# First mixer: the convolution as products of 32 channels by 4 shifted taps on column groups, and the short levels of linear attention as 32x32 blocks

### Which function is being tuned?

```python
def gla_mixer(q, k, v, gate_lr, out_gate, w_gate, b_gate, norm_g):
    # S_t = diag(alpha_t) S_{t-1} + k_t v_t^T ;  o_t = q_t S_t;  4 heads, DK 32, DV 64
    log_a = jax.nn.log_sigmoid((gate_lr @ w_gate + b_gate).astype(f32)) / GLA_GATE_TAU
...
        b = jnp.cumsum(gi, axis=2)
        diff = b[:, :, :, None, :] - b[:, :, None, :, :]
        decay = jnp.exp(jnp.where(causal[:, :, None], diff, -jnp.inf))
        scores = jnp.einsum('bhik,bhjk,bhijk->bhij', qi, ki, decay)
        o = o_inter + jnp.einsum('bhij,bhjv->bhiv', scores, vi)
...
    o = rms_norm(o, norm_g).reshape(B, S, H * DV)
    o = o * jax.nn.silu(out_gate.astype(f32))

def conv_mixer(u, w, b, gn_g, gn_b):      # 256 channels, 31 taps, causal
    a, gt = jnp.split(u, 2, axis=-1)
    z = a * jax.nn.sigmoid(gt)
    zp = jnp.pad(z, ((0, 0), (CONV_WIDTH - 1, 0), (0, 0)))
    y = lax.conv_general_dilated(zp, w[:, None, :].astype(dt), (1,), 'VALID',
                                 dimension_numbers=('NWC', 'WIO', 'NWC'),
                                 feature_group_count=CONV_CH) + b
...
    return jax.nn.silu(yn).astype(dt)     # yn: y normed over groups of 64 channels

def diff_attention(q, k, v, ...):         # 4 heads, two 256x256 causal score maps each
    a = p[:, :, 0] - lam * p[:, :, 1]
    return jnp.einsum('bhqk,bhkv->bhqv', a.astype(vh.dtype), vh)
```

### Which lines change?

The convolution becomes 64 TensorE products. SyncE copies the convolution's input, SBUF to SBUF, in 16 DMAs into tiles of 32 channels by 4 shifts (128 rows), and VectorE builds all weights in one operation: for each group of 32 channels and each 4 taps a 128x32 block of four diagonals. Eight such products add up for one group (32 taps, the last one zero), and the four groups of a channel tile write to the four column groups of 32 PSUM partitions. The diagonals on ScalarE and the multiply-adds on VectorE are gone; ScalarE adds the bias when it copies the result out. In linear attention, the distances 16 to 1 and the diagonal are formed for all four heads as 192 products of 32x32 blocks along the diagonal, masked by one operation and summed by six; the distances 128, 64 and 32 are 28 plain products (`far`), which ScalarE copies into their places of a tile that GpSimd has cleared. The order of the work after chunk E is changed too: norms of the first two parts earlier, weight splits, probabilities, values and pieces of the output projection in another interleaving. The tap weights and one shift tile use buffers that the second block's modulation needs later, so the load of `c` starts later. Removed bodies, which stand in the kernel above, and plain changes of order on VectorE behind the first norm are left out.

```diff
-        v["mk"], v["stt"], v["glr"] = sc(16, [128, 8, 128]), sc(20, [128, 2, 3, 128]), sc(23, [16, 256])
-        v["dg"], v["zT"] = self.view(gf, 1024, [128, 8, 128]), self.view(gf, 2048, [128, 2, 288])
+        v["mk"], v["glr"] = sc(16, [128, 4, 2, 192]), sc(23, [16, 256])
+        v["stt"], v["zT"] = self.view(gf, 192, [128, 4, 3, 128]), self.view(gf, 2048, [128, 2, 288])
+        v["tapw"] = self.adaw.rearrange("p a (g k c) -> p (a g) k c", g=4, k=8)
+        v["shift"] = [sc(16, [128, 3, 2, 284])[:, g] for g in range(3)] + [self.view(self.crow, 0, [128, 2, 284])]
...
-    TAPS = [(ct, k) for ct in range(2) for k in range(19)]
-    LATE_TAPS = [(ct, k) for k in range(19, 31) for ct in range(2)]
...
-        def taps(a, b):
...
-        def cross(h):
...
-        def levels(h, blk):
...
-        def linear(h):
...
+        def taps(ct):
+            if ct == 0:
+                pe.wait_ge(self.s_shift, 256)
+                pe.wait_ge(*V("tapw"))
+            for k in range(8):
+                for g in range(4):
+                    mm = pe.matmul(ps[32 * g:32 * g + 32, 4 + ct, 0:256], v["tapw"][:, 4 * ct + g, k, :],
+                                   v["shift"][g][:, ct, 4 * k:4 * k + 256], start=k == 0, stop=k == 7)
+            mm.then_inc(*P.done("tap", ct))
+        def near():
+            pe.wait_ge(*V("ke", 1))
+            for blk in range(2):
+                for l in range(6):
+                    for b in range(4):
+                        c = slice(128 * blk + 32 * b, 128 * blk + 32 * b + 32)
+                        for h in range(4):
+                            hp = slice(32 * h, 32 * h + 32)
+                            a, z = (ke[hp, l + 3, c], qe[hp, l + 3, c]) if l < 5 else (qk[hp, 1, c], qk[hp, 0, c])
+                            at = 192 * blk + 32 * l
+                            mm = pe.matmul(ps[32 * b:32 * b + 32, h, at:at + 32], a, z, start=True, stop=True)
+            mm.then_inc(*P.done("near"))
+        def far():
+            pe.wait_ge(*V("gm"))
+            heads = [slice(32 * h, 32 * h + 32) for h in range(4)]
+            for h, hp in enumerate(heads):
+                pe.matmul(ps[:, h, 0:128], ke[hp, 0, 0:128], qe[hp, 0, 128:256], start=True, stop=True)
+            for blk in range(2):
+                for h, hp in enumerate(heads):
+                    c = 128 * blk
+                    pe.matmul(ps[0:64, h, 128 + 64 * blk:192 + 64 * blk], ke[hp, 1, c:c + 64], qe[hp, 1, c + 64:c + 128],
+                              start=True, stop=True)
+            for blk in range(2):
+                for b in (0, 64):
+                    for h, hp in enumerate(heads):
+                        c = 128 * blk + b
+                        mm = pe.matmul(ps[b:b + 32, h, 256 + 32 * blk:288 + 32 * blk], ke[hp, 2, c:c + 32], qe[hp, 2, c + 32:c + 64],
+                                       start=True, stop=True)
+            mm.then_inc(*P.done("far"))
+        def linear():
+            pe.wait_ge(*A("far"))
+            pe.wait_ge(*V("ls"))
+            for h in range(4):
+                c, o, w = INC["C"][0] + 64 * h, ps[:, 4, :].rearrange("p (t h d) -> p t h d", t=2, h=4)[:, :, h], stt[:, h]
+                pe.matmul(o[:, 0], w[:, 0, :], pj[:, 0, c:c + 64], start=True, stop=True)
+                pe.matmul(o[:, 1], w[:, 2, :], pj[:, 0, c:c + 64], start=True, stop=False)
+                mm = pe.matmul(o[:, 1], w[:, 1, :], pj[:, 1, c:c + 64], start=False, stop=True)
+            mm.then_inc(*P.done("ov"))
...
-        taps(0, 10)
         chunk("C", 1, 0)
-        taps(10, 20)
         chunk("C", 1, 1)
-        taps(20, 30)
+        taps(0)
         chunk("D", 0, 0, A("pj", M0, "C"))
-        cross(0)
-        levels(0, 0)
-        taps(30, 32)
+        taps(1)
         chunk("D", 0, 1, V("pj", M0, "C"))
-        levels(0, 1)
-        taps(32, 34)
+        near()
         chunk("D", 1, 0)
-        levels(1, 0)
-        taps(34, 36)
         chunk("D", 1, 1)
-        linear(0)
-        levels(1, 1)
-        taps(36, 38)
+        far()
         chunk("E", 0, 0, A("pj", M0, "D", 0))
-        cross(1)
-        levels(2, 0)
-        chunk("E", 0, 1, A("pj", M0, "D"))
-        linear(1)
-        levels(2, 1)
-        chunk("E", 1, 0)
-        cross(2)
-        levels(3, 0)
-        chunk("E", 1, 1)
-        pe.wait_ge(*V("yf"))
+        pe.wait_ge(*A("yf", 1))
         for t in range(2):
             for ct in range(2):
                 tr = pe.transpose(ps[:, 5, (2 * t + ct) * 128:(2 * t + ct) * 128 + 128], v["yf"][:, ct, 128 * t:128 * t + 128], ident)
         tr.then_inc(*P.done("yT"))
-        linear(2)
-        levels(3, 1)
+        chunk("E", 0, 1, A("pj", M0, "D"))
+        linear()
+        chunk("E", 1, 0)
+        chunk("E", 1, 1)
         chunk("F", 0, 0, A("pj", M0, "E", 0))
-        cross(3)
         chunk("F", 0, 1, A("pj", M0, "E"))
-        linear(3)
         turn_pair(0)
         chunk("F", 1, 0)
         scores(0)
         turn_pair(1)
         chunk("F", 1, 1)
+        scores(1)
         turn_pair(2)
-        scores(1)
-        turn_pair(3)
         turned_probs(0)
-        values(0)
         turn_mix(0)
         scores(2)
+        values(0)
         out(0, range(0, 4), 0, A("pj", M0, "F"))
+        turn_mix(1)
         turned_probs(1)
-        turn_mix(1)
+        out(1, range(0, 4), 0, V("pj", M0, "F"))
+        turn_pair(3)
         values(1)
+        turned_probs(2)
         scores(3)
-        out(1, range(0, 4), 0, V("pj", M0, "F"))
-        turned_probs(2)
+        out(0, range(0, 4), 1, A("pc", M0, 2))
+        values(2)
         turn_head(0)
-        values(2)
-        out(0, range(0, 4), 1, A("pc", M0, 2))
+        out(1, range(0, 4), 1)
         turned_probs(3)
         turn_head(1)
         values(3)
         turn_head(2)
         out(1, range(4, 6), 0)
         out(0, range(6, 7), 0)
+        out(1, range(6, 7), 0)
         turn_head(3)
-        out(1, range(6, 7), 0)
         for c in range(2):
             out(c, range(7, 8), 0)
-        out(1, range(0, 4), 1)
         out(0, range(4, 8), 1)
         self.norm_pe(pe, MOE, 0)
         out(1, range(4, 8), 1)
             sp.dma_start(self.x[:, t, :], xs[:, t, :]).then_inc(self.s_x[t], 16)
...
+            if n == 2:
+                sp.wait_ge(*self.A("zT"))
+                for k in range(4):
+                    for g in range(4):
+                        sp.dma_start(v["shift"][g][32 * k:32 * k + 32], v["zT"][32 * g:32 * g + 32, :, k:k + 284])\
+                            .then_inc(self.s_shift, 16)
...
+        pool.memset(self.m0_tiles()["stt"], 0.0).then_inc(*G.done("blank"))
...
-        def taps(a, b):
...
-        def cross(h):
...
-        def linear(h):
...
+        def conv(ct):
+            act.wait_ge(*P("tap", ct))
+            act.activation(v["yf"][:, ct, :], ps[:, 4 + ct, 0:256], ACT.Identity, scale=1.0,
+                           bias=self.col("convb")[:, ct:ct + 1]).then_inc(*A.done("yf", ct))
+        def far():
+            stt, src = v["stt"], ps[:, 0:4, :]
+            act.wait_ge(*P("far"))
+            act.wait_ge(*G("blank"))
+            act.activation(stt[:, :, 2, :], src[:, :, 0:128], ACT.Copy)
+            act.activation(stt[0:64, :, 0:2, 64:128], src[0:64, :, 128:256].rearrange("p h (k c) -> p h k c", k=2), ACT.Copy)
+            for b in (0, 64):
+                ins = act.activation(stt[b:b + 32, :, 0:2, b + 32:b + 64],
+                                     src[b:b + 32, :, 256:320].rearrange("p h (k c) -> p h k c", k=2), ACT.Copy)
+            ins.then_inc(*A.done("far"))
+        def linear():
+            act.wait_ge(*P("ov"))
+            act.activation(v["o"], ps[:, 4, :].rearrange("p (t h d) -> p t h d", t=2, h=4), ACT.Copy).then_inc(*A.done("o"))
...
-        taps(0, 10)
+        self.split_act(act, 6)
-        taps(10, 20)
-        self.split_act(act, 6)
-        taps(20, 30)
-        taps(30, 34)
-        cross(0)
-        taps(34, 38)
+        conv(0)
+        conv(1)
+        act.dma_start(self.crow, self.io["c"].to_broadcast([128, D])).then_inc(self.s_c, 16)
+        far()
-        linear(0)
+        act.wait_ge(*P("yT"))
+        act.activation(self.mix[:, :, 256:512], ps[:, 5, :].rearrange("p (t c) -> p t c", t=2), ACT.Copy).then_inc(*A.done("y"))
+        linear()
-        cross(1)
-        linear(1)
+        chunk("E")
-        chunk("E")
-        cross(2)
-        act.wait_ge(*P("yT"))
-        act.activation(self.mix[:, :, 256:512], ps[:, 5, :].rearrange("p (t c) -> p t c", t=2), ACT.Copy).then_inc(*A.done("y"))
-        linear(2)
-        cross(3)
-        linear(3)
+        act.wait_ge(*V("yn"))
+        act.activation(v["y"], v["y"], ACT.Silu).then_inc(*A.done("m2"))
+        exps(0)
+        turned_pair(1)
+        self.split_act(act, 13)
-        act.wait_ge(*V("yn"))
-        act.activation(v["y"], v["y"], ACT.Silu).then_inc(*A.done("m2"))
-        turned_pair(1)
-        exps(0)
-        turned_pair(3)
+        exps(1)
-        exps(1)
```

(208 more changed lines are left out.)

7 lines of the change are left out of this document (removed).

### Where does the old version spend its time?

One profiled execution on the slowest core, in us unless ns is written; L12 is line 12 of the kernel. 1 busy time (PEld: TensorE's weight loads), 2 busy tenths in 40 slices (PEclk: granted clock), 3 DMA queues, 4 the chain that ended last, 5 costly groups with the idle time before them and its releaser, 6 DMA issues. The chain is left out here.

```text
span 1462.3 us, 20537 instructions
## 1 busy us (share of the span) xinstructions
PE 1418.6 (97%) x8168; PEld 1220.2 (83%) x8168; DVE 1153.3 (79%) x1615; ACT 780.5 (53%) x1117; POOL 38.1 (3%) x47
## 2 busy tenths in 40 slices
PE   8998999999999999999999999999999999999997
PEld 6886888998888888788788888888888787888886
DVE  6797788899789888776778987889888676777643
ACT  7546555764555544646565543655535655555541
POOL 0021000000000000100000000000000100000000
PEclk9999999999999999999999999999999999999999
DMA  9123376998568778433357869578686441476450
GB/s 357 58 88 114 123 255 253 370 373 312 188 259 323 281 294 299 173 119 142 116 197 287 320 248 334 217 310 323 239 326 234 163 141 62 145 298 220 173 187 29
DMA packets 57150, 327.18 MB, mean 224 GB/s; under 512 B 6608, under 2 KB 7120, under 8 KB 27600
## 3 DMA queue, kind: packets, MB, share of 16 engines
q1 hardware_dynamic: 55440, 322.76, 59.1%
q10 hardware_dynamic: 1616, 3.12, 0.6%
HBM read 324.80 MB, written 1.05 MB: 223 GB/s over the span
## 5 line engine op out<-in xcount | busy, mean ns | idle before, releaser
L341 DVE TENSOR_TENSOR wlo<-raw,whi 128x2048 fp32r<-128x2048 f32 (+2 forms) x236 | 533.6, 2265 | 83.7 <-ACT whi L334 82.5
L334 ACT ACTIVATE whi<-raw 128x2048 fp32r<-128x2048 f32 (+2 forms) x236 | 446.0, 1895 | 134.7 <-PE ps L1619 88.2
L1371 PE MATMUL ps<-hreg_r,whi 128*128 128x512 f32 x1504 | 359.4, 391 | 0.7 <-DVE mix L1554 0.5
L1371 PEld LDWEIGHTS ps<-hreg_r,whi 128*128 128x128 f32 x1504 | 276.7, 188 | 54.8 <-DVE mix L1554 0.7
L382 DVE CUSTOM_DVE_ANT_0 adaw<-adaw,crow,colp 128x1024 f32<-128x1024 f32 x144 | 182.6, 1280 | 33.6 <-DMA adaw<-in_wada 33.5
L1380 PEld LDWEIGHTS ps<-hreg_r,wlo 128*128 128x128 f32 x1504 | 192.5, 191 | 7.0
L1380 PE MATMUL ps<-hreg_r,wlo 128*128 128x256 f32 x1504 | 195.6, 283 | 0.0
L1548 ACT ACTIVATE mix<-ps 128x512 f32<-128x512 f32 x93 | 55.6, 598 | 219.6 <-PE ps L1380 216.9
L1611 PE MATMUL ps<-whi,ireg_r 128*128 128x512 f32 x416 | 129.3, 392 | 0.0
L1615 PE MATMUL ps<-wlo,ireg_r 128*128 128x512 f32 x416 | 128.3, 389 | 0.0
L1619 PE MATMUL ps<-whi,ireg_r 128*128 128x512 f32 x416 | 128.1, 389 | 0.0
(11 more groups left out here) (420 smaller groups left out, 1823.8 us busy)
## 6 DMA issues: line engine op xcount, KB each, us to landing
raw<-in_wu SPq DMA_DIRECT2D x182, 1024.0 KB, 5.7
adaw<-in_wada SPq DMA_DIRECT2D x144, 512.0 KB, 5.1
raw<-in_wx SPq DMA_DIRECT2D x48, 1024.0 KB, 5.5
raw<-in_wu SPq DMA_DIRECT2D x4, 568.0 KB, 5.2
raw<-in_wu SPq DMA_DIRECT2D x2, 544.0 KB, 5.7
x<-in_x SPq DMA_DIRECT2D x2, 512.0 KB, 4.3
out<-hreg SPq DMA_DIRECT2D x2, 512.0 KB, 2.7
crow<-in_c ACTq DMA_DIRECT2D x1, 512.0 KB, 8.2
```

The lines of the kernel that those rows point to most:

```text
L334: act.activation(self.whi[:, m, 0:width], self.raw[:, n % NRAW, 0:width], ACT.Copy).then_inc(*self.A.done("hi", n))
L341: dve.tensor_tensor(self.wlo[:, m, 0:width], self.raw[:, n % NRAW, 0:width], self.whi[:, m, 0:width].bitcast(F32), ALU.subtract).then_inc( ...
L1371: pe.matmul(self.ps[:, b, :], self.whi[:, m, c:c + 128], self.hboth[:, kt], start=kt == 0, stop=False)
```

### What were the times without the change?

| | |
|---|---|
| time before, median of 3 runs | 1465.98 us (1465.02 to 1466.62) |
| the profiled execution: time, span | 1464.26 us, 1462.3 us |
| busy PE / weight load / DVE / ACT / POOL | 1418.6 (97%) / 1220.2 (83%) / 1153.3 (79%) / 780.5 (53%) / 38.1 us (3%) |
| instructions | 20537, of them 8168 matmul records |
| DMA | 327.18 MB, mean 224 GB/s over the span |
| granted TensorE clock, mean | 0.995 |

### What happened to the run time?

New time over old: 1.0057, so slower.

The changed kernel takes 1475.72 us (median of 4 runs, 1473.70 to 1476.73) against 1466.3 us (median of 4 runs of the kernel before, one more than in the table above); the ratio is 1.0057, 95% interval 1.0039 to 1.0074: 0.57% slower, where 0.8% faster was forecast. The profiled execution has a span of 1474.6 us (before 1462.3), PE busy 1406.8 us (before 1418.6) and a mean granted clock of 0.987.

What follows compares the result with a forecast made beforehand. The prediction took TensorE to bound the kernel where the change acts, VectorE following closely. An 11 us gain on TensorE plus about 3 us of gap and slow clock, less 2 us, made 12 us less: 1454 us, between 1440 and 1468 us.

Steps and rivals of the forecast that it cites:

- the 2 us that it gave back for waits and weaker cover: Loss of 2 us for new waits on shift copies and mask, and weaker cover at the output projection's end.
- The products: On TensorE, new taps (10 us), 192 blocks (12 us) and far products (3 us): 25 us replace 36 us.
- the strongest way to the other side: Column groups don't overlap, small blocks cost half a level product: 58 us for 36, about 1488 us; slower had chance 0.14.
- TensorE bounds the front, so an 11 us saving there is a gain of 11 us less 2 us for new waits: TensorE's windows are full up to 110 us, so its 11 us saving counts, less 2 us given back.
- VectorE is freed, so the attention chain starts earlier and some 3 us of the gap and the slow clock close: VectorE loses 24 multiply-adds and eight mask trees; about 3 us of TensorE's 3.86 us gap and slow clock close.
- The end of the mixer: Weaker cover at the end of the output projection, priced within the 2 us given back.
- What the mixer gains reaches the end: Later stages keep TensorE full, so the mixer's gain, 12 us in all, was expected to reach the end.

### Why was the prediction wrong?

The main cause of the slowdown is the new order of the work behind chunk F, which the forecast priced only with a part of the 2 us that it gave back for waits and weaker cover. From the first attention transposes to the first product of the experts (the tail) the kernel before takes 53.8 us and the changed one 66.5 us, with the same TensorE products. With all new products kept and only this order put back, that stretch took 55.6 us and the kernel 1465.56 us, 0.9994 of the time before (0.9984 to 1.0003), where the changed kernel has 1.0057 (1.0039 to 1.0074). The forecast took 11 us off TensorE ahead of that stretch and 3 us off the gap in it, and gave back 2 us.

- **The products.** The forecast let 25 us replace 36.2 us on TensorE, with 10 us for the taps. This was right in direction and too small: the taps took 10.2 us, the 192 blocks 3.9 us of work where 12 us were estimated, the far products 1.4 us where it had 3. That the taps fit the 10 us is chance: nearly half of them ran at the lower clock, and at full clock four abreast take 0.22 us a pass, 7 us for the 32 passes. The estimate for the blocks scaled a full product's price by its columns and left out that blocks on different row and column groups run abreast: a record of a block lasts 201 ns on average, and 149 of them fit into 1.45 us. The Trainium skill (TensorEngine Tiling (Array Packing), Tiling Modes) states that different tiles can load weights and multiply in parallel; this trace agrees, with four tap products on four column groups starting within 0.02 us. So the strongest way to the other side, that column groups don't overlap, did not come about: the kernel became slower in another way.
- **TensorE bounds the front, so an 11 us saving there is a gain of 11 us less 2 us for new waits.** This step failed. TensorE had been full there, from the transposes of the convolution's input to the first attention transposes (73.9 us of 73.9). With 16.5 us less to do, it waits 12.8 us: 4.3 us for the shift copies, which the change itself brought in, 3.4 us in two holes inside the new blocks, and 5.1 us for the scaled keys. With lower clock behind these waits, the front is 3.1 us shorter. The keys are a chain that had been covered: TensorE came to the transposes 7.9 us earlier than before (99.06 against 106.95 us), but VectorE scaled the first keys only 0.75 us earlier. VectorE's new order has a part in it, for it sums for the keys' norm behind the operations that finish the other two norms. VectorE in the changed kernel, and last its scaling in the kernel before:

```profile
99.11 1.21 DVE L1129 TENSOR_REDUCE st<-mix 128x16 f32<-128x1024 f32 x1
...
103.62 0.43 DVE L1281 TENSOR_TENSOR ireg<-ireg,st 128x256 f32<-128x256 f32 x1 [0.90 <-POOL st L883]
...
104.37 0.43 DVE L1291 TENSOR_TENSOR ireg<-ireg,st 128x256 f32<-128x256 f32 x1
```

  With the old order behind chunk F, the taps behind two projections, those sums ahead of the other norms and the scaling ahead of a weight split, the wait for the keys was 1.92 us and the kernel took 1459.52 us, 0.9949 of before (0.9935 to 0.9962): the products as such do save time. How the gain divides between the two moves was not tried.
- **VectorE is freed, so the attention chain starts earlier and some 3 us of the gap and the slow clock close.** This step failed the most, by its sign. The chain did start 2.8 us earlier, but the gap at the first blend grew from 3.86 to 5.34 us, and one of 5.49 us came up at the third and one of 3.21 us at the norm. VectorE has less to do in the tail (34.2 us against 40.7 us) and is idle at the blends: it runs in order and stands in weight splits that wait for ScalarE, 4.58 us ahead of the first blend and 4.77 us ahead of the third. The forecast counted VectorE's load and did not read its new order. Nor did the lighter load close the gap by itself: with the old order put back the wait at the first blend was 3.85 us. Moving two splits behind the blends gave back some 4 us (1471.35 us, 1.0024), and a wait of 3.2 us came up at the fourth blend.
- **The end of the mixer.** The forecast gave part of its 2 us for the weaker cover at the end of the output projection. The piece of it that was moved away had covered the norm; putting it back alone left the time unchanged (1475.86 us), since it then was missing ahead of the fourth head's probabilities. That piece, the two splits and the taps together gave 1466.29 us, 0.9997 of before (0.9980 to 1.0014), with a tail of 57.5 us.
- **What the mixer gains reaches the end.** This held in the main, with the sign reversed: of the 12.3 us that the profiled execution is longer, 9.9 us are there when the experts begin. From there to the end it is 1301.6 us before and 1304.0 us after, within the 1301.6 to 1307.7 us that this stretch took in the profiles of all kernels tried.

So the two splits and that piece account for most of what the tail lost: with them moved, and the taps too, 8.9 of the 12.7 us are gone. Single repairs uncover the next wait, and it stays open which places of the new order make up the rest.

### What carries over to other kernels?

When products are taken out of a full engine, look at what it will wait for next, and at what the new products bring along: here 16.5 us less work made the stretch 3.1 us shorter, since TensorE then waited for new copies, for the keys and inside the new products. A change of order is priced by following each in-order engine to the operation that another one waits for: two splits for later products stood ahead of blends, and moving them took the waits there from 5.34 to 1.99 us and from 5.49 us to none, however idle VectorE was. Test new work and new order apart: here the new products, with their waits covered, would have been kept and the new order dropped.

### What did the runs show of the hardware?

The 16 small shift copies were held up by their issue: each lands 2.0 us after it (median), but they follow each other every 0.64 us on their queue, so that they take 10.3 us from first to last (the timeline of SyncE's queue in the changed kernel; three are summed in a row):

```profile
34.70 2.04 SPq L865 DMA_DIRECT2D hreg<-greg  x3
...
44.45 0.60 SPq L865 DMA_DIRECT2D crow<-greg  x1
```

The 384 records of the 32x32 blocks start about every 10 ns (149 in 1.45 us), but with two holes of 0.92 and 2.46 us that nothing in the profile releases. Their cause was not tried. One candidate is that TensorE ran out of instructions: from 60 to 72 us the profile counts three transfers of instructions (0.05 MB), and none in the kernel before at that time; no run shows that this is it.

Three waits of TensorE cost more than their length. Behind those of 4.29, 5.34 and 5.49 us the granted clock was at or near its lower level: 0.50 from 46.5 to 52 us, 0.50 from 121.2 to 126 us and 0.54 from 139.9 to 145 us. Over the whole tail it was 0.85, against 0.94 before. Behind the 3.22 us at the fourth blend, in the run with the two splits moved, it was 1.00 (145.2 to 148 us).
